# Hybrid convolution and differential-attention block: VectorE's late splits reordered, one transfer cut in two

## The edit

Low half 3 of the late weights is made one step earlier, behind the map subtraction of step 5; low half 4 goes from inside the last step to behind the first tile's attention split; 6, 7 and 8 each stand later; and the first mixed rows are split before low half 9. TensorE multiplies 8 tiles of step 6's values, not 4, before it turns the first tile's attention. `conv_back` is read in two transfers with a semaphore each, and the first mix waits for the first alone. No computation is added or removed.

```diff
--- before.py
+++ after.py
@@ -224,7 +224,7 @@
     return len([m for m in range(n + 1) if ring_slot(m) == ring_slot(n)])
 
 
-LATE_BY_STEP = {4: 1, 5: 2, 6: 3}
+LATE_BY_STEP = {4: 1, 5: 2}
 LATE_IN_STEP = {2: (1,), 3: (2, 3), 4: (4,), 5: (5,), 7: (6, 7), 8: (8, 9), 9: (10, 11)}
 DISTANCE_STEPS = 4 * SEQ // BANK
 
@@ -446,7 +446,7 @@
     late_loaded = [sem(f"late_loaded{u}") for u in range(LATE_CHUNKS)]
     late_hi_ready, late_lo_ready = sem("late_hi_ready"), sem("late_lo_ready")
     post_g_loaded, gate_back_loaded = sem("post_g_loaded"), sem("gate_back_loaded")
-    conv_back_loaded, x_own_loaded = sem("conv_back_loaded"), sem("x_own_loaded")
+    conv_back_loaded, x_own_loaded = [sem(f"conv_back_loaded{i}") for i in range(OWN)], sem("x_own_loaded")
     attn_hi_ready, mixed_ready, mixed_hi_ready = sem("attn_hi_ready"), sem("mixed_ready"), sem("mixed_hi_ready")
     out_ssq_ready, out_step, out_rstd_ready = sem("out_ssq_ready"), sem("out_step"), sem("out_rstd_ready")
     gained_ready, out_sum_ready = sem("gained_ready"), sem("out_sum_ready")
@@ -688,7 +688,8 @@
 
         wait_filled(sp, ("p_t", STEPS - 2, key_blocks(STEPS - 2) - 1))
         sp.wait_ge(conv_spilled, 16)
-        sp.dma_start(conv_back[:, :, :], dram["conv_spill"]).then_inc(conv_back_loaded, 16)
+        for i in range(OWN):
+            sp.dma_start(conv_back[:, i, :], dram["conv_spill"][:, i, :]).then_inc(conv_back_loaded[i], 16)
 
         wait_filled(sp, ("pv", STEPS - 1))
         sp.dma_start(x_own[:, :, :], dram["own_rows"].rearrange("i p d -> p i d")).then_inc(x_own_loaded, 16)
@@ -1623,11 +1624,12 @@
             if s + 2 < STEPS:
                 split_query(s + 2)
             subtract_maps(s - 1)
+            if s == 5:
+                split_late(3)
 
         last = STEPS - 1
         for piece in pieces(last)[:FRONT[last]]:
             add_distance(last, *piece)
-        split_late(4)
         invert_sum(last - 1)
         set_coefficient(last - 1)
         subtract_maps(last - 1)
@@ -1639,24 +1641,26 @@
 
         copy_attention(0)
         split_attention(0)
+        split_late(4)
         split_late(5)
-        split_late(6)
         invert_sum(STEPS - 1)
         set_coefficient(STEPS - 1)
         subtract_maps(STEPS - 1)
         gate_out(STEPS - 2)
+        split_late(6)
         split_late(7)
-        split_late(8)
         dve.wait_ge(gate_back_loaded, 32)
-        dve.wait_ge(conv_back_loaded, 16)
+        dve.wait_ge(conv_back_loaded[0], 16)
         mix(0, 0)
         mix(0, 1)
+        split_late(8)
+        split_mixed(0)
         split_late(9)
-        split_mixed(0)
         split_late(10)
         split_late(11)
         gate_out(STEPS - 1)
         split_attention(1)
+        dve.wait_ge(conv_back_loaded[1], 16)
         mix(1, 0)
         mix(1, 1)
         dve.wait_ge(post_g_loaded, 16)
@@ -1985,9 +1989,9 @@
                 turn_query(s + 2)
             times_values(s - 2)
         turn_probs(STEPS - 2)
-        times_values(STEPS - 2, end=CHUNKS)
+        times_values(STEPS - 2, end=TILES // 2)
         turn_attention(0)
-        times_values(STEPS - 2, first=CHUNKS)
+        times_values(STEPS - 2, first=TILES // 2)
         attention_out(0, 0)
         attention_out(0, 1)
         turn_probs(STEPS - 1)
```

## The computation

```python
h = rmsnorm(x, norm_pre_g[l])
proj = h @ w_in[l]
u_c, z_c, q, k, v, z_a, g = split_cols(proj)
y_c = conv_branch(u_c, z_c, ...)          # GLU, causal conv of 31 taps, layernorm, projection
o = diff_attention(q, k, v, lam, lambda_init, subln_g[l])
y_a = (o * jax.nn.silu(z_a)) @ w_attn_proj[l]
gates = jax.nn.sigmoid(g.reshape(B, S, N_BRANCH, D_MODEL))
mixed = gates[:, :, 0] * y_c + gates[:, :, 1] * y_a
out = mixed @ w_out[l]
x = x + rmsnorm(out, norm_post_g[l])
```

## Where the time went without the edit

| of the kernel before | |
|---|---|
| median of 3 runs | 416.46 us |
| the profiled execution's own time | 415.71 us |
| its span, slowest core | 413.9 us |
| spans of the 8 cores | 410.6 to 413.9 us |
| PE busy | 394.6 us (95%) |
| DVE busy | 280.4 us (68%) |
| ACT busy | 196.3 us (47%) |
| POOL busy | 62.6 us (15%) |
| granted TensorE clock, mean of a core | 0.997 to 1.000 of full speed |
| DMA | 59.85 MB, mean 145 GB/s |

### One profiled run, no edit

How to read it: one execution, slowest core, us unless ns; L and a number is a source line. 1 busy time by engine, 2 the same in 40 slices (tenths; PEclk the granted TensorE clock), 3 DMA queues, 4 the chain that set the end, 5 groups by cost and what they waited for, 6 DMA issues and landing times.

```text
span 413.9 us, 5342 instructions; the slowest of 8 cores (410.6 to 413.9 us)
## 1 busy us (share of the span) xinstructions
PE 394.6 (95%) x2007; PEld 333.1 (80%) x2007; DVE 280.4 (68%) x469; ACT 196.3 (47%) x298; POOL 62.6 (15%) x109
## 2 busy tenths in 40 slices
PE   1999999999999999999999999999999999898994
PEld 1999987888887888888888888888888788687783
DVE  1888978999999629747143253277468998987242
ACT  4847846717665553183143342022045984964120
POOL 0020103502114300300021110200110221422000
PEclk9999999999999999999999999999999999999999
DMA  7989945556889695100563502000201401592011
GB/s 186 323 273 340 315 139 152 203 161 188 273 259 290 219 303 173 44 0 2 162 249 150 178 0 103 25 0 2 83 20 65 158 33 42 169 296 68 39 51 51
DMA packets 17969, 59.85 MB, mean 145 GB/s; under 512 B 1932, under 2 KB 2584, under 8 KB 17688
## 3 DMA queue, kind: packets, MB, share of 16 engines
q1 hardware_dynamic: 17224, 58.21, 43.4%
q10 hardware_dynamic: 720, 1.30, 1.3%
HBM read 55.31 MB, written 4.20 MB: 144 GB/s over the span
## 4 chain that ended last, share of the span: by engine, by line
PE 77%; DVE 7%; DMA 6%; issue 5%; ACT 3%; SPq 0%; DVEq 0%; POOLq 0%; POOL 0%; ACTq 0%
PE banks L1691 49%; PE banks L1794 16%; PE banks L1720 4%; PE banks L1906 3%; PE banks L1764 3%; DMA x_raw<-x_cols 2%; PE banks L1926 2%; DVE scores L1310 2%; DMA conv_back<-conv_spill 2%; DMA own_all<-own_first 2%; DVE probs L1340 1%; DVE x_parts L1138 1%; DVE conv_out L1219 1%; DVE late_lo L1138 1%; ACT x_parts L743 1%
## 5 line engine op out<-in xcount | busy, mean ns | idle before, releaser
L1691 PE MATMUL banks<-kv_hi,x_parts 128*128 128x512 f32 x320 | 98.9, 390 | 0.0
L1691 PEld LDWEIGHTS banks<-kv_hi,x_parts 128*128 128x128 f32 x320 | 59.7, 188 | 12.2
L1691 PE MATMUL banks<-kv_lo,x_parts 128*128 128x512 f32 x160 | 62.3, 390 | 0.0
L1794 PE MATMUL banks<-x_parts,kv_hi 128*128 128x512 f32 x192 | 59.5, 391 | 0.0
L1219 DVE SCALAR_TENSOR_TENSOR conv_out<-conv_in,small,conv_out 128x256 f32<-128x256 f32 x120 | 49.0, 476 | 0.0
L1138 DVE TENSOR_TENSOR w_lo<-w_raw,w_hi 128x1024 fp32r<-128x1024 f32 x36 | 43.2, 1219 | 7.8 <-ACT w_hi L728 7.8
L728 ACT CAST w_hi<-w_raw 128x1024 fp32r<-128x1024 f32 x35 | 36.1, 1047 | 20.0 <-DMA w_raw<-w_early 19.8
L1794 PEld LDWEIGHTS banks<-x_parts,kv_hi 128*128 128x128 f32 x192 | 35.8, 188 | 7.5
L1691 PE MATMUL banks<-w_hi,own_hi 128*128 128x512 f32 x96 | 38.2, 397 | 0.0
L1691 PE MATMUL banks<-w_hi,own_lo 128*128 128x512 f32 x96 | 37.9, 394 | 0.0
L1691 PE MATMUL banks<-w_lo,own_hi 128*128 128x512 f32 x96 | 37.8, 394 | 0.0
(11 more groups left out here) (180 smaller groups left out, 714.4 us busy)
## 6 DMA issues: line engine op xcount, KB each, us to landing
w_raw<-w_early SPq DMA_DIRECT2D x35, 512.0 KB, 6.0
x_raw<-x_cols SPq DMA_DIRECT2D x16, 512.0 KB, 4.5
late_raw<-w_late SPq DMA_DIRECT2D x12, 512.0 KB, 4.3
kv_raw<-w_early SPq DMA_DIRECT2D x8, 512.0 KB, 16.4
rows_early<-x_rows SPq DMA_DIRECT2D x8, 512.0 KB, 6.1
rows_late<-x_rows SPq DMA_DIRECT2D x8, 512.0 KB, 5.3
b_raw<-w_early SPq DMA_DIRECT2D x4, 512.0 KB, 16.2
gate_spill<-gate_piece SPq DMA_DIRECT2D x4, 512.0 KB, 5.2
```

The costliest lines, as they stand in the source:

```text
L1691: done = nc.tensor.matmul(out, a, w, start=first and part == 0, stop=last and part == 2)
L1794: done = nc.tensor.matmul(out.rearrange("p (a b n) -> p a b n", a=2, b=2), w[:, k, cols], x, start=k == 0 and part == 0, stop=k == KD - 1 ...
```

## Timing with the edit

Change in run time: -0.58%.

The changed kernel took 414.23 us, median of 12 runs, against 416.75 us of the kernel before in 12 runs beside it: ratio 0.9942, 95% interval 0.993 to 0.9954, some 2.4 us faster. The forecast was 413.7 us, with a range of 412.8 to 415.2.

The account below looks back on a forecast made before the run. TensorE was taken to bound the end, so waits removed before the output projection at 379.24 us count: 1.0 + 0.6 + 0.9 and about 0.3 for banks, 2.8 us; 416.46 - 2.8 = 413.7 us, range 412.8 to 415.2.

Parts of the forecast that it names:

- Low half 3, moved into a hole of 1.29 us in VectorE's list: Before 345.12 us on VectorE: the 1.22 us half fits there, removing TensorE's 1.0 us wait for the probabilities.
- VectorE's last step of attention moves up by two halves: Last step on VectorE: distance additions and gating come about 2.4 us earlier without two low halves of 1.22 us.
- The reads' issue moves up by 2.4 us: conv_back, issued at 363.9 us, follows the last scores some 2.4 us earlier; the mix can begin near 371.4, not 374.24.
- Of TensorE's 1.3 us wait for the mixed rows 0.9 goes: At TensorE's turn near 373.5 us: some 0.4 us stays as a wait for the mix's second half.
- The later turn of the attention: TensorE does 8 value tiles before the turn instead of 4, removing its 0.6 us wait for the gated attention.
- Low half 8 behind the mix counts: On VectorE: low half 8, 1.22 us, out of the way helps the mix begin near 371.4 us.
- Smaller waits for banks: On TensorE: smaller waits for banks add about 0.3 us to the gain.
- The halves behind the mix come in time, and the tail is the same: After the mix: low halves 8 to 11 still come before their use and the tail is unchanged.
- the way in which the change could have ended slower: Halves packed behind the mix come late for the output projection, TensorE waits for each: 417.5 us; slower given 0.03.

Follow-up runs that it names:

- VectorE's order alone: Kernel before with only VectorE's new order of low halves; conv_back stays one transfer, turn after 4 value tiles; mean span 411.4 us against 412.9 before.
- the cut alone: Kernel before with conv_back read in two transfers and nothing else; mean span 412.7 us against 412.9 before.

## Looking back

### Why the prediction was nearly right, and where its sum was off

The main cause of the gain: the output projection is released by VectorE's first mix, and the change moves that mix forward. In every kernel traced the projection begins 5.0 us behind it, and 34.6 to 34.95 us remain from there to the end. With one half of the late weights put back ahead of the mix and nothing else, all six cores compared began the projection 0.8 us later. Counted from TensorE's first scores of the last step, the mix moved from +23.56 to +21.38 us on the median core, 2.18 us, which is the 2.4 us of the ratio 0.9942 within its interval (1.9 to 2.9 us). Of the 2.18 us, 1.7 is VectorE being free earlier (+22.8 to +21.1) and 0.5 a shorter wait for the read of the convolution rows (median 0.75 to 0.23 us). The 1.7 comes about so: VectorE gates step 5's attention 1.45 us earlier; it then waits 1.0 us for the turned attention instead of 0.7, and takes it up 1.1 us earlier; and a wait of 0.45 us for GpSimd ahead of the gating of step 6 is gone. Four low halves stand between the turned attention and the mix before and after, since half 4 came in there as half 8 went out.

The forecast was 413.7 us, 2.8 us faster than before; 414.23 us was measured, 2.4 us faster. Point by point:

- **Low half 3, moved into a hole of 1.29 us in VectorE's list, removes TensorE's 1.0 us wait for the probabilities.** Right: that wait is gone from the trace. With this half alone put back into the changed kernel the wait of 0.99 us returned and the output projection came 1.1 us later.
- **VectorE's last step of attention moves up by two halves (3 and 4) of 1.22 us each, 2.4 us.** Too large; it moved by 1.45 us. VectorE gated step 5's attention at 362.34 us, 12.05 us behind the first scores, and at 360.93, 10.60 us behind, in the change. Some 0.4 us went ahead of the map subtraction, which came 2.0 us earlier: a half takes 1.14 us from its start to that of the next operation (350.26 to 351.40), not 1.22, and ScalarE's exponentials, at whose end VectorE goes on, came only 1.0 us earlier. The next half a microsecond went to GpSimd: its `o_rstd` now arrives 0.44 us after VectorE wants it. That operation took 1.40 us beside VectorE's map subtraction and 0.55 us later on, and the one ahead of it, `o_var`, 1.13 us and 0.26. The Trainium skill, page "SBUF — State Buffer", section "Who interferes with whom", says that a VectorE instruction with two SBUF inputs contends with a GpSimd one that reads SBUF, that the port pair they share is an exclusive lock, and that the order of issue decides who blocks. This trace agrees: the long `o_rstd` starts at 356.83 us inside a subtraction of two SBUF score rows that ends at 357.82, and is done at 358.23. So do all eight kernels traced: over their 50 full-clock cores, with eight such operations each, `o_rstd` took 1.39 to 1.45 us all 100 times that it began during such a subtraction and 0.55 us all 300 times that it did not. GpSimd spans in a profile are rough, but the 0.44 us is idle time of VectorE.
- **The reads' issue moves up by 2.4 us, the first half lands earlier still, and with low half 8 out of the way the mix begins near 371.4 us, which is +21.1.** This missed by 0.3 us at the median (+21.38) and by 1.0 on the slowest core (+22.08). VectorE's own list did reach the mix at +21.1, by the terms named above. But the issue moved with the last scores, by 1.45 us, and the first half took 8.0 to 9.9 us to land (median 9.2) where the whole had taken 9.3 to 10.4 (median 9.9), so on 5 of 8 cores VectorE still waited, 0.20 to 0.92 us. With the first tile's gate rows read ahead of the second's, neither of the two cores compared waited and the projection stood at +26.06 and +26.16, against a median of +26.38.
- **Of TensorE's 1.3 us wait for the mixed rows 0.9 goes.** This is the term of the sum that missed: the wait went from a median of 0.9 us to 0.7. TensorE reached its attention projection 2.0 us earlier, not 1.6, and the mix followed by only 2.18. Mixing one half of the tile takes VectorE 1.33 us and turning it takes TensorE 0.66, so TensorE, there early, still waited 0.6 us for the second half even on the three cores where the mix waited for nothing.
- **The later turn of the attention (8 value tiles ahead of it, not 4) is worth 0.6 us on TensorE.** The wait did go: the turn had been waiting 0.64 us. But TensorE's savings ahead of the mix are not what the end waits for. With the early turn put back into the change the attention projection came 0.55 us later and the output projection only 0.17 us later, by the longer `o_var` of GpSimd: it took 1.24 us where it began inside VectorE's last map subtraction and 0.26 us just ahead of it.
- **Low half 8 behind the mix counts.** Right, though half 4 came in ahead of the mix as it went out: put back ahead of it, the projection began 0.8 us later, at +27.18 to +27.21 on six cores, with no core waiting for a read.
- **Smaller waits for banks give 0.3 us.** The waits that the profile names gave nothing: TensorE's for ScalarE's `probs_t` are 1.6 us before and after. Its attention projection did come 0.4 us earlier than the two waits account for, but the end does not hang on that.
- **The halves behind the mix come in time, and the tail is the same.** Right: 34.65 us from the start of the output projection to the end before, 34.67 after, at the median, so the way in which the change could have ended slower did not occur.

In sum the direction and the chain were right, and the size was 0.4 us too large. The prediction added up TensorE's waits, 2.8 us; in its own terms the 1.9 us ahead of the mixed rows were 2.0, and the 0.9 us at the mixed rows was 0.2. Its own moments for the mix, 374.24 and 371.4 us, give 2.8 us as well, against 2.18 measured. Two of the terms on TensorE, the 0.6 us of the turn and the 0.3 us of the banks, hardly reach the mix; that they filled up a total near the measured one was luck. VectorE's order alone moved the projection by 1.0 us (two cores) and the cut alone by 0.66; together 2.0, with the turn 2.18. Alone each runs into the other's bound: with the order alone VectorE waited 1.0 and 1.4 us for the undivided read, with the cut alone it was free only at +22.8. The sum of the two parts alone, 1.67 us, falls short of the 2.0; as one of them rests on two cores that differ by 0.4, the size of that shortfall is not secure.

What stays open: how much of VectorE's lost microsecond GpSimd's long operations cost by themselves, since every kernel had this overlap in the last step; and why the same read takes 8.0 us to land on one core and 9.9 on another of one execution.

### What to carry to other kernels

Find the one hand-over that releases the last uninterrupted stretch, here VectorE's first mix ahead of 39.6 us that did not change, and cost a reordering by how far that moment moves, not by the waits that vanish from the busiest engine's list. Where two things arrive there within a microsecond of each other, here an engine's list and a read, each one improved alone runs into the other (1.0 and 0.66 us of the 2.0), and both have to move together. Work that moves out of an in-order list moves what follows only until the next partner's result is the later one: 2.4 us taken out gave 1.45 here.

### What the runs showed of the hardware that was not expected

- Halving a 1 MB read on a busy queue brought its first half only a little sooner: a median of 9.2 us from issue to landing over eight cores (8.0 to 9.9) instead of 9.9 (9.3 to 10.4). The second half landed 1.0 to 2.7 us behind the first. With only the first tile's gate rows issued ahead of it the first half took 9.3 and 8.6 us (two cores), within the same range. Half the bytes took far more than half the time; what stands ahead of the transfer in the queue may say more, which was not separated.
- The engines' parts of this stretch repeat to 0.03 us over the cores of an execution (attention projection at +15.53 to +15.56 before), while the landing varies by 1 to 2 us (9.3 to 10.4 us behind the issue before, 8.0 to 9.9 after). A trace of one core can so show the landing as the bound, as core 4 does with 0.92 us, when three other cores have no such wait.
- GpSimd's one-column power took 0.55 us, and 1.39 to 1.45 us where it began during VectorE's subtraction of two score rows in SBUF; beside VectorE's addition of a distance row in SBUF to scores in a bank it still took 0.55. A start 0.1 us ahead of the subtraction or 0.2 us into it made 0.26 or 1.24 us of the small operation before it. Moving VectorE's work a few tenths of a microsecond can so cost more than it saves.
